# A hybrid decoder layer on one core: the order of the first weight splits and of the memory tokens' load

## Chip, core and metric

The kernel runs on one core of one Trainium2 chip. The metric is the device time of one execution in microseconds, less is better; the figure for the kernel before is the median of 3 runs. Times inside the trace count from the start of the span of one profiled execution.

## What is computed

One layer (DEPTH = 1) for one sequence of 256 tokens of width 1024, with 256 memory tokens, followed by a final norm. Cut to its frame, the reference is:

```python
xn = rmsnorm(h, norm_mix_g[l])
proj = xn @ w_in[l]                       # (256 x 1024) @ (1024 x 2632)
q, k, v, iq, ik, iw, u, qm = jnp.split(proj, split_points, axis=-1)
y_attn = dsa_attention(q, k, v, iq, ik, iw)              # top 64 keys by the index scores
y_pool = multiscale_pool(u, pool_w_group[l], pool_scale[l])
y_mem = memory_attention(qm, rmsnorm(mem, mem_norm_g[l]), w_mem_kv[l])
gates = jax.nn.sigmoid(xn @ w_gate[l] + b_gate[l]).reshape(B, S, N_BRANCHES, D)
merged = (gates[:, :, 0] * (y_attn @ w_proj_attn[l]) + gates[:, :, 1] * (y_pool @ w_proj_pool[l])
          + gates[:, :, 2] * (y_mem @ w_proj_mem[l]))
h = h + merged @ w_out[l]
h = h + moe(rmsnorm(h, norm_ffn_g[l]), ...)              # top 4 of 32 experts, clamped SwiGLU
return rmsnorm(h, norm_final_g)
```

All arrays are float32.

## The kernel before

The program is written engine by engine: each engine has one block of code, its instructions run in the order in which they stand there, and semaphores tie the engines together. It has two long stages. The front computes projections, attention, pooling, gates and the output projection; its weights come in 17 blocks, most of 1024 x 512 (2 MB), in the order of `FRONT` (A, IQ, Q, K, V, QM, KV, six gate blocks, ...), through a ring of four places. The second stage streams the 32 experts' weights in pieces of 2 MB through eleven places. Block A holds 656 columns: index keys, index weights and the pooling input. Block IQ holds the index queries.

Most products of the front are taken in three passes with split operands: a high part, rounded on ScalarE, and a low part, the difference to the exact value. For weights this is done in units: two of a block's eight 128-row chunks at a time, four units to a block, so A is units 0 to 3, IQ units 4 to 7, Q units 8 to 11. For each unit

- ScalarE's `split(u)` (its instruction is line 597) waits until the unit slot is free, for the first unit of a block also until the block has landed, and writes the high part `unit_hi`;
- GpSimd (line 564) subtracts and writes the low part `unit_lo`. It does nothing else in this stage;
- TensorE (`project`, its matmuls are line 1239) waits for the low part and runs 12 matmuls: two chunks, two halves of the tokens, three passes.

There are three unit slots, so `split(u)` from unit 3 on waits for the matmuls of unit `u - 3`.

The input is scaled by VectorE, transposed by TensorE (line 1220) in four pairs of chunks `("xT", j)`, and evicted by ScalarE (line 618) in eight quarters of 256 columns, two for each j, as the high part `xT_hi`; VectorE takes the low part `xT_lo` of each (line 854). Unit j of block A needs both parts of pair j.

ScalarE's order at the start: squares and root of the input; the evictions of pairs 0 and 1; unit 0; the evictions of pairs 2 and 3; units 1, 2, 3 and 4; then a wait for the memory tokens, their two squares (line 579) and their root; then units 5 to 10 without other work between.

SyncE issues the loads, and its order is the order of the queue: the input, block A, the rope table, the memory tokens (1 MB, line 477), IQ, Q, K, nine small constants, V, and from there on each block when the low parts of the block that it overwrites are done (line 474). Behind the last output block it moves 24 short rows of biases (lines 508 and 509), and then the experts' first pieces (line 493).

Of the kernel before, what the change touches and what calls it, by code (L numbers as in the profile page):

```python
# [182 lines left out]
def hybrid_layer_kernel(nc, x, mem, w_in, w_gate, w_proj_attn, w_proj_pool, w_proj_mem, gains, pool_w_group,  # L183
# [3 lines left out]
    with ctx:  # L187
# [231 lines left out]
        def rows(w):  # L419
            return w.rearrange("(k p) n -> p k n", p=P)  # L420
# [16 lines left out]
        def both_arrived(eng):  # L437

            block_arrived(eng, "PA")
            n = FRONT.index("PPM")  # L440
            eng.wait_ge(got_block[n % RING_SLOTS], 16 * (n // RING_SLOTS + 2))
# [4 lines left out]
        def rounds_of(eng):  # L446
            return nc.values_load(rounds_i[0:1, 0:1], engines=[eng.engine], min_val=1, max_val=MAX_ROUNDS)

        @block.sync
        def _(sp):  # L450
            for b in range(B):
                sp.dma_start(h_s[:, b, :], x[0, b * P:(b + 1) * P, :]).then_inc(got_x[b], 16)
            win = rows(w_in[0])
            wgt = rows(w_gate[0])
            src = {"A": [(win[:, :, C_IK:C_QM], 0)], "IQ": [(win[:, :, C_IQ:C_IK], 0)], "Q": [(win[:, :, C_Q:C_K], 0)],
                   "K": [(win[:, :, C_K:C_V], 0)], "V": [(win[:, :, C_V:C_IQ], 0)], "QM": [(win[:, :, C_QM:IN_W], 0)],
                   "KV": [(rows(w_mem_kv[0]), 0)], "PA": [(rows(w_proj_attn[0]), 0)],
                   "PPM": [(rows(w_proj_pool[0]), 0), (rows(w_proj_mem[0]), 2048)],
                   "O0": [(rows(w_out[0])[:, :, 0:512], 0)], "O1": [(rows(w_out[0])[:, :, 512:1024], 0)]}
            for g in range(6):  # L460
                src[f"G{g}"] = [(wgt[:, :, 512 * g:512 * (g + 1)], 0)]
            for n, name in enumerate(FRONT):
                if n >= RING_SLOTS:
                    before_it = FRONT[n - RING_SLOTS]
                    if before_it in LAST_SPLIT:
                        sp.wait_ge(lo_ready, LAST_SPLIT[before_it])
                    else:
                        sp.wait_ge(bank_filled, LAST_USE[before_it])
                for ap, at in src[name]:
                    k, cols = ap.shape[1], ap.shape[2]  # L470
                    s = (n % RING_SLOTS) * RS + at
                    dst = ring[:, s:s + k * cols].rearrange("p (k n) -> p k n", n=cols)

                    sp.dma_start(dst, ap).then_inc(got_block[n % RING_SLOTS], 16)
                if name == "A":
                    sp.dma_start(rope[:], rope_c.rearrange("(b p) c -> p b c", p=P)).then_inc(got_rope, 16)
                    sp.dma_start(mem_s[:], mem.rearrange("a (b p) d -> p (a b) d", p=P)).then_inc(got_mem, 16)
                if name == "K":
                    consts = [(iota[:], iota_c), (before_f[:], before_c), (causal[:], causal_c), (fold[:], expert_c),
                              (pool_a, pool_c.rearrange("(b p) g t -> p b g t", p=P)),  # L480
                              (wg_s[0:HD], pool_w_group[0].rearrange("(j h) c d -> h c j d", h=2)[0]),
                              (wg_s[HD:P], pool_w_group[0].rearrange("(j h) c d -> h c j d", h=2)[1]),
                              (br_s[:, 0, :], b_router.to_broadcast([P, NE])), (br_s[:, 1, :], b_router.to_broadcast([P, NE]))]
                    for dst, s in consts:
                        sp.dma_start(dst, s).then_inc(got_const, 16)

            def load(e, n, slot):

                if n < UP_PIECES:
                    src_w = w_up[bass.ds(e, 1), n, :, :].rearrange("a p n -> (a p) n")  # L490
                else:
                    src_w = w_down[bass.ds(e, 1), n - UP_PIECES, :, :].rearrange("a p n -> (a p) n")
                sp.dma_start(wslot[slot], src_w).then_inc(got_piece[slot], 16)


            last = {n % RING_SLOTS: name for n, name in enumerate(FRONT)}

            def load_over(name):

                for q in range(RING_SLOTS):  # L500
                    if last[q] == name:
                        load(0, q, q)

            sp.wait_ge(bias_split, 1)
            for i in range(3):
                for q in range(4):
                    rows_of, row = slice(NE * q, NE * (q + 1)), slice(NE * i, NE * (i + 1))
                    sp.dma_start(b_part[row, 512 * q:512 * q + 512], b_split[i][rows_of, 0:512]).then_inc(got_parts, 16)
                    sp.dma_start(b_part[row, UP_W + 256 * q:UP_W + 256 * q + 256], b_split[i][rows_of, 512:768])\
                      .then_inc(got_parts, 16)  # L510
            sp.wait_ge(bank_filled, FILLED["o", PAIRS - 1])
            load(1, 0, 6)
            sp.wait_ge(act_emptied, EMPTIED["gate", 3 * KC - 1])
            load(1, 2, 8)
            load(1, 4, 10)
            sp.wait_ge(lo_ready, LAST_SPLIT["P"])
            load_over("PA")
            load_over("PPM")
            sp.wait_ge(got_parts, 24 * 16)
            sp.wait_ge(merged_lo_ready, KC)  # L520
            load(1, 1, 7)
            for name in ("O0", "O1"):
                sp.wait_ge(lo_ready, LAST_SPLIT[name])
                load_over(name)
            sp.wait_ge(bank_filled, FILLED["out", B - 1, 1])
            for q in range(4, 6):
                load(0, q, q)
            sp.wait_ge(bank_filled, FILLED["part", B - 1])
            sp.wait_ge(scaled, 4 * B)
            load(1, 3, 9)  # L530

            def load_group(g, first):

                e0, n_group = g
                for m in range(first, GROUP * PIECES):
                    sp.wait_ge(piece_used, n_group * (GROUP * PIECES) + PIECE_BEFORE[m] + 1)
                    load(e0 + m // PIECES, m % PIECES, SLOT_OF[m])

            load_group((0, 0), WSLOTS)
            with sp.Fori(1, NE // GROUP) as g:  # L540
                load_group((g * GROUP, g), 0)
            sp.wait_ge(route_done, 1)
            rounds = rounds_of(sp)
            with sp.If(rounds > 1):
                with sp.Fori(1, rounds) as r:
                    with sp.Fori(0, NE // GROUP) as g:
                        load_group((g * GROUP, r * (NE // GROUP) + g), 0)
            sp.wait_ge(glu_done, NE * rounds)
            sp.dma_start(gf_bc, norm_final_g.to_broadcast([P, D])).then_inc(got_late, 16)
            for n in range(2 * B):  # L550
                b, cols = n // 2, slice(n % 2 * 512, n % 2 * 512 + 512)
                sp.wait_ge(g_final, n + 1)
                sp.dma_start(out[0, b * P:(b + 1) * P, cols], fin[:, b, cols]).then_inc(stored, 16)
            sp.wait_ge(stored, 16 * 2 * B)
# [12 lines left out]
        def _(act):  # L567
# [18 lines left out]
            def split(u):  # L586

                if u >= UNIT_SLOTS:
                    which, value = unit_read(u - UNIT_SLOTS)
                    act.wait_ge({"unit_used": unit_used, "bank_filled": bank_filled}[which], value)  # L590
                if u == 0 or UNITS[u][0] != UNITS[u - 1][0]:
                    if UNITS[u][0] == "P":
                        both_arrived(act)
                    else:
                        block_arrived(act, UNITS[u][0])
                src, hi, _ = unit_views(u)
                nc.scalar.activation(hi, src, ACT.Copy).then_inc(hi_ready, 1)  # L597
# [12 lines left out]
                return bank(name)  # L610


            act.wait_ge(dve_emptied, EMPTIED["gains"])
            for j in range(4):
                t = empty(("xT", j))
                for c in range(2):
                    k = 2 * j + c
                    ins = nc.scalar.activation(xT_hi[:, k, :], t[:, c * S:(c + 1) * S], ACT.Copy, scale=gT[:, k:k + 1])
                ins.then_inc(xT_hi_ready, 1)
                if j == 1:  # L620
                    split(0)
            for u in range(1, 4):
                split(u)
            split(4)
            act.wait_ge(got_mem, 16)
            squares_of(mem_s, 8, 0)
# [1041 lines left out]
```

## Time and profile before

| | us |
|---|---|
| median of 3 runs (1165.15 to 1165.49) | 1165.3 |
| the profiled execution | 1163.97 |
| its span | 1162.2 |
| TensorE busy with matmuls | 1101.0 (95%) |
| VectorE busy | 353.0 (30%) |
| ScalarE busy | 234.6 (20%) |
| GpSimd busy | 146.8 (13%) |
| moved by DMA | 444.25 MB, 382 GB/s over the span |

The shares are means over stages with different limits: the front, up to some 235 us, reads 41 MB in its first 200 us, the experts' stage streams over 400 MB. The granted TensorE clock is at its full level in nearly all of the span. PE stands for TensorE's matmuls, PEld for its weight loads, DVE for VectorE, ACT for ScalarE, POOL for GpSimd, SP for SyncE, and a name with q (SPq) for an engine's instruction queue.

### The profile page before, as it was taken

The page shows a single profiled execution, that of the slowest core. Times are in us where ns is not written, and L with a number is a line of the kernel's source. Part 1 is how long each engine was busy: PE and PEld are TensorE (multiplying, and loading weights), DVE is VectorE, ACT ScalarE, POOL GpSimd, SP SyncE. Part 2 cuts the span into 40 slices and gives each one's busy share as a digit, 9 for nine tenths or more (in the row PEclk, how much of TensorE's full clock was granted, in tenths as well). Part 3 has the DMA queues.
Part 4 walks back from the last instruction along what each step waited for, and adds up shares of the span by engine and source line. Part 5 has one row for each costly group of instructions (what it writes and reads, how often), then busy time and mean ns, then how long its engine had stood idle before and what let it go on. Part 6 is the DMA issues. An engine that isn't in the chain of part 4 may idle for free.

```text
span 1162.2 us, 14372 instructions
## 1 busy us (share of the span) xinstructions
PE 1101.0 (95%) x5720; PEld 507.0 (44%) x5720; DVE 353.0 (30%) x762; ACT 234.6 (20%) x429; POOL 146.8 (13%) x67
## 2 busy tenths in 40 slices
PE   8999999999999999999999999999989999989996
PEld 7889999843333333333333333333333333333332
DVE  4586565432222222222222212222222222222222
ACT  5454554421111111111111111111111111111112
POOL 5862667600000000000000000000000000000000
PEclk9999999999999999999999999999999999999999
DMA  9764446999999999999999999999999999999994
GB/s 354 243 207 145 145 146 219 430 426 400 429 426 429 426 430 424 428 427 427 429 427 427 427 426 429 426 429 427 428 427 427 428 426 429 426 429 427 427 427 178
DMA packets 50284, 444.25 MB, mean 382 GB/s; under 512 B 6138, under 2 KB 9644, under 8 KB 25644
## 3 DMA queue, kind: packets, MB, share of 16 engines
q1 hardware_dynamic: 48448, 442.17, 91.2%
q10 hardware_dynamic: 1772, 1.14, 0.4%
q8 instruction: 51, 0.84, 0.3%
q14 instruction: 13, 0.11, 0.0%
HBM read 441.66 MB, written 1.05 MB: 381 GB/s over the span
## 4 chain that ended last, share of the span: by engine, by line
PE 59%; DMA 33%; DVE 4%; ACT 2%; issue 1%; POOL 0%; SPq 0%; DVEq 0%; ACTq 0%
PE psum L1565 23%; DMA ring<-in_w_up 18%; PE psum L1239 14%; DMA gm_area<-in_w_up 14%; PE psum L1601 12%; PE psum L1516 3%; DVE gate_area L1164 1%; DVE gate_area L1168 1%; DVE gate_area L1162 1%; PE psum L1588 1%; ACT gate_area L803 1%; PE psum L1574 1%; PE psum L1314 1%; PE psum L1336 1%; PE psum L1386 0%
## 5 line engine op out<-in xcount | busy, mean ns | idle before, releaser
L1565 PE MATMUL psum<-ring,gate_area 128*64 128x512 f32 x1152 | 263.7, 599 | 20.8 <-DMA ring<-in_w_up 13.3
L1133 DVE TENSOR_TENSOR h_s<-psum,h_s 128x512 f32<-128x512 f32 x132 | 82.0, 683 | 422.7 <-PE psum L1516 422.7
L1565 PEld LDWEIGHTS psum<-ring,gate_area 128*64 128x64 f32 x1152 | 80.2, 137 | 190.7 <-issue 157.8
L564 POOL TENSOR_TENSOR unit_lo<-ring,unit_hi 128x1024 fp32r<-128x1024 f32 (+1 forms) x62 | 146.3, 2367 | 76.9 <-ACT unit_hi L597 76.8
L797 ACT ACTIVATE gate_area<-gate_area 128x512 f32<-128x512 f32 x32 | 20.1, 630 | 526.4 <-DVE gate_area L1160 526.4
L1601 PE MATMUL psum<-ring,gate_area 128*64 128x512 f32 x512 | 116.8, 595 | 4.0 <-ACT gate_area L803 4.0
L1160 DVE TENSOR_SCALAR gate_area<-psum 128x512 f32<-128x512 f32 x32 | 22.1, 692 | 272.1 <-PE psum L1574 272.1
L597 ACT ACTIVATE unit_hi<-ring 128x1024 fp32r<-128x1024 f32 (+1 forms) x62 | 64.0, 1037 | 50.0 <-PE psum L1239 49.0
L1516 PE MATMUL psum<-pT_s,gate_area 64*128 64x512 f32 x264 | 65.6, 615 | 0.7 <-ACT pT_s L807 0.7
L1565 PE MATMUL psum<-gm_area,gate_area 128*64 128x512 f32 x256 | 59.5, 596 | 6.2 <-DMA gm_area<-in_w_up 6.2
L1601 PEld LDWEIGHTS psum<-ring,gate_area 128*64 128x64 f32 x512 | 35.3, 136 | 68.9 <-issue 59.3
L807 ACT ACTIVATE pT_s<-psum 128x512 f32<-128x512 f32 x32 | 19.1, 598 | 221.7 <-PE psum L1601 221.7
L1497 PE MATMUL psum<-xn_area,gate_area 128*64 128x512 f32 x264 | 62.3, 592 | 0.7 <-DVE gate_area L1105 0.7
L1239 PE MATMUL psum<-xT_hi,unit_hi 128*128 128x256 f32 x208 | 60.3, 290 | 0.0
L1239 PE MATMUL psum<-xT_hi,unit_lo 128*128 128x256 f32 x208 | 58.8, 283 | 0.0
L1239 PE MATMUL psum<-xT_lo,unit_hi 128*128 128x256 f32 x208 | 58.8, 283 | 0.0
L1565 PE MATMUL psum<-qe_area,gate_area 128*64 128x512 f32 x192 | 43.4, 594 | 2.2 <-DMA qe_area<-in_w_up 2.2
L1565 PE MATMUL psum<-xv_area,gate_area 128*64 128x512 f32 x192 | 43.5, 595 | 0.3 <-DMA xv_area<-in_w_up 0.3
L1516 PEld LDWEIGHTS psum<-pT_s,gate_area 64*128 64x128 f32 x264 | 22.7, 186 | 43.2 <-issue 41.7
L1239 PEld LDWEIGHTS psum<-xT_hi,unit_hi 128*128 128x128 f32 x208 | 39.8, 191 | 3.8 <-issue 2.0
L1239 PEld LDWEIGHTS psum<-xT_lo,unit_hi 128*128 128x128 f32 x208 | 39.8, 191 | 0.0
L1239 PEld LDWEIGHTS psum<-xT_hi,unit_lo 128*128 128x128 f32 x208 | 39.8, 191 | 0.0
(241 smaller groups left out, 1237.1 us busy)
## 6 DMA issues: line engine op xcount, KB each, us to landing
ring<-in_w_up SPq DMA_DIRECT2D x72, 2048.0 KB, 34.9
ring<-in_w_down SPq DMA_DIRECT2D x32, 2048.0 KB, 36.5
gm_area<-in_w_up SPq DMA_DIRECT2D x16, 2048.0 KB, 37.3
qe_area<-in_w_up SPq DMA_DIRECT2D x12, 2048.0 KB, 35.9
xv_area<-in_w_up SPq DMA_DIRECT2D x12, 2048.0 KB, 35.0
pl_area<-in_w_down SPq DMA_DIRECT2D x8, 2048.0 KB, 38.6
my_area<-in_w_up SPq DMA_DIRECT2D x8, 2048.0 KB, 37.8
qe_area<-in_w_down SPq DMA_DIRECT2D x8, 2048.0 KB, 35.6
```

What stands on the lines that cost most here:

```text
L564: nc.gpsimd.tensor_tensor(lo, src, hi.bitcast(F32), ALU.subtract).then_inc(lo_ready, 1)
L597: nc.scalar.activation(hi, src, ACT.Copy).then_inc(hi_ready, 1)
L797: nc.scalar.activation(sig, glu, ACT.Sigmoid, scale=ALPHA).then_inc(sig_ready, 1)
L803: nc.scalar.activation(actT, psum[:, ACT_BANK, :].rearrange("p (q c) -> p q c", c=P), ACT.Copy)\
L807: nc.scalar.activation(y_s, psum[:, DOWN_BANK, :], ACT.Copy).then_inc(y_ready, 1)
L1133: nc.vector.tensor_tensor(h_s[:, b, cols], psum[:, BACK_BANKS[j], :], h_s[:, b, cols], ALU.add).then_inc(added, 1)
L1160: nc.vector.tensor_scalar(glu, psum[:, 0, :], LIMIT, None, ALU.min).then_inc(glu_ready, 1)
L1239: ins = nc.tensor.matmul(t, lhs[a], rhs[b], start=(first and n == 0), stop=(last and n == 2))
L1497: ins = nc.tensor.matmul(psum[hf * SLOTS:(hf + 1) * SLOTS, XE_BANK, :], sel_slot[:, b, :], xn2[:, b, hf * 512:hf * 512 + 512], start=(b == ...
L1516: nc.tensor.matmul(psum[:, BACK_BANKS[j], :], putT[part, b, :], y_s[part, :], start=True, stop=True).then_inc(put_done, 1)
L1565: ins = nc.tensor.matmul(psum[lo:lo + SLOTS, c, :], lhsT, w[:, at:at + 512], start=(k == 0), stop=False)
L1601: ins = nc.tensor.matmul(psum[c * SLOTS:(c + 1) * SLOTS, DOWN_BANK, :], lhsT, w[:, at:at + 512], start=(f == 0), stop=(f == KC - 1))
```

## The change

ScalarE does unit 0 ahead of the evictions of the input, as soon as block A has landed. The evictions of pairs 0 and 1 follow, then unit 1, the evictions of pair 2, unit 2, the evictions of pair 3, unit 3 and unit 4. SyncE issues the load of the memory tokens behind block IQ instead of ahead of it. Nothing is added or removed: the instructions and the bytes are the same, and only their order on the two engines differs. The wait for the gains' copy, ahead of the evictions, stays with the evictions.

```diff
--- before.py
+++ after.py
@@ -474,6 +474,7 @@
                     sp.dma_start(dst, ap).then_inc(got_block[n % RING_SLOTS], 16)
                 if name == "A":
                     sp.dma_start(rope[:], rope_c.rearrange("(b p) c -> p b c", p=P)).then_inc(got_rope, 16)
+                if name == "IQ":
                     sp.dma_start(mem_s[:], mem.rearrange("a (b p) d -> p (a b) d", p=P)).then_inc(got_mem, 16)
                 if name == "K":
                     consts = [(iota[:], iota_c), (before_f[:], before_c), (causal[:], causal_c), (fold[:], expert_c),
@@ -610,6 +611,7 @@
                 return bank(name)
 
 
+            split(0)
             act.wait_ge(dve_emptied, EMPTIED["gains"])
             for j in range(4):
                 t = empty(("xT", j))
@@ -617,10 +619,9 @@
                     k = 2 * j + c
                     ins = nc.scalar.activation(xT_hi[:, k, :], t[:, c * S:(c + 1) * S], ACT.Copy, scale=gT[:, k:k + 1])
                 ins.then_inc(xT_hi_ready, 1)
-                if j == 1:
-                    split(0)
-            for u in range(1, 4):
-                split(u)
+                if j == 1 or j == 2:
+                    split(j)
+            split(3)
             split(4)
             act.wait_ge(got_mem, 16)
             squares_of(mem_s, 8, 0)
```

## Rows read from the trace of the kernel before

**Rows 1.** The page, chain that ended last: shares by engine.

```profile
PE 59%; DMA 33%; DVE 4%; ACT 2%; issue 1%; POOL 0%; SPq 0%; DVEq 0%; ACTq 0%
```

**Rows 2.** Stretches: length, busy of PE, PEld, DVE, ACT, POOL; clock, DMA share, GB/s.

```profile
9.70:26.00 16.30, 12.50 (x75) 10.95 (x74) 7.62 (x21) 12.10 (x21) 12.12 (x7) 1.00 1.05 389
26.00:233.00 207.00, 206.96 (x1450) 184.38 (x1448) 131.23 (x282) 104.34 (x193) 134.23 (x56) 1.00 0.61 222
196.00:1136.00 940.00, 893.76 (x4320) 330.39 (x4318) 224.18 (x482) 124.29 (x223) 24.36 (x11) 1.00 1.00 426
```

**Rows 3.** All waits of TensorE from 26 to 233 us: total, times, longest.

```profile
PE psum L1239 <- POOL unit_lo L564: 0.8, 1, 0.8
```

**Rows 4.** All waits of SyncE's queue from 150 to 200 us.

```profile
SPq L474 <- POOL unit_lo L564: 27.1, 2, 13.6
```

**Rows 5.** Timeline of SyncE: start, us, instruction; first expert weights.

```profile
194.01 0.58 SPq L493 DMA_DIRECT2D qe_area<-in_w_up  x1
```

**Rows 6.** Chain in order of time, 0 to 40 us: start, us, what.

```profile
13.88 2.03 PE psum L1239 x12
...
18.09 1.06 ACT unit_hi L597
...
22.59 2.87 POOL unit_lo L564
...
25.51 8.48 PE psum L1239 x36
```

**Rows 7.** Timeline of ScalarE, 0 to 30 us; in brackets idle time before.

```profile
9.88 1.57 ACT L618 ACTIVATE xT_hi<-psum,gT 128x256 fp32r<-128x256 f32 x4 [2.36 <-PE psum L1220]
11.32 0.77 ACT L597 ACTIVATE unit_hi<-ring 128x656 fp32r<-128x656 f32 x1
11.96 1.58 ACT L618 ACTIVATE xT_hi<-psum,gT 128x256 fp32r<-128x256 f32 x4
...
19.06 1.04 ACT L579 ACTIVATE gate_area<-mem_s 128x1024 f32<-128x1024 f32 x1
...
21.47 2.00 ACT L597 ACTIVATE unit_hi<-ring 128x1024 fp32r<-128x1024 f32 x2
...
28.58 1.06 ACT L597 ACTIVATE unit_hi<-ring 128x1024 fp32r<-128x1024 f32 x1 [2.73 <-PE psum L1239]
```

**Rows 8.** Timeline of SyncE, first loads: block A, memory tokens, blocks IQ, Q, K.

```profile
1.66 0.44 SPq L474 DMA_DIRECT2D ring<-in_w_in  x1
...
2.76 0.88 SPq L477 DMA_DIRECT2D mem_s<-in_mem  x1
3.68 10.14 SPq L474 DMA_DIRECT2D ring<-in_w_in  x3
```

**Rows 9.** DMA issues, KB, us to landing: A, tokens, IQ, Q (from 4.7 us).

```profile
ring<-in_w_in SPq DMA_DIRECT2D x1, 1312.0 KB, 8.0
mem_s<-in_mem SPq DMA_DIRECT2D x1, 1024.0 KB, 9.6
ring<-in_w_in SPq DMA_DIRECT2D x1, 2048.0 KB, 14.1
ring<-in_w_in SPq DMA_DIRECT2D x1, 2048.0 KB, 18.6
```

**Rows 10.** Timeline of GpSimd: low parts of unit 0 and unit 4.

```profile
12.16 1.57 POOL L564 TENSOR_TENSOR unit_lo<-ring,unit_hi 128x656 fp32r<-128x656 f32 x1 [11.21 <-ACT unit_hi L597]
...
19.23 2.41 POOL L564 TENSOR_TENSOR unit_lo<-ring,unit_hi 128x1024 fp32r<-128x1024 f32 x1 [0.24 <-ACT unit_hi L597]
```

**Rows 11.** Timeline of VectorE: low parts of the input's eight quarters.

```profile
10.82 1.66 DVE L854 SCALAR_TENSOR_TENSOR xT_lo<-psum,gT,xT_hi 128x256 fp32r<-128x256 f32 x4 [1.65 <-ACT xT_hi L618]
12.91 1.66 DVE L854 SCALAR_TENSOR_TENSOR xT_lo<-psum,gT,xT_hi 128x256 fp32r<-128x256 f32 x4 [0.43 <-ACT xT_hi L618]
```

**Rows 12.** Timeline of TensorE: first matmul of unit 4, first of unit 5.

```profile
21.79 0.47 PE L1239 MATMUL psum<-unit_hi,xT_hi 128*128 128x512 f32 x1
...
25.51 0.50 PE L1239 MATMUL psum<-unit_hi,xT_hi 128*128 128x512 f32 x1 [0.76 <-POOL unit_lo L564]
```

## The prediction

> **What bounds the kernel now.** I read the chain that ended last first: by engine it is matmul work and weight transfers, and every other engine together is under a tenth [rows 1]. The view by stretches then says where each of the two rules. From 26 to 233 us, the projections, attention and gates, TensorE is busy 206.96 of 207 us; from 196 to 1136 us, the experts' weights, the DMA engines are full all the time at 426 GB/s; from 9.7 to 26 us neither holds, TensorE works 12.50 of 16.30 us [rows 2]. So the holes the change can reach are those before 26 us, and a hole that goes there counts at the end if everything behind it moves with it.
>
> It does move. After 26 us TensorE waits once, for 0.8 us at 25.51, and then not at all until 233 us [rows 3]; so the front is one rigid piece that starts with that matmul. The weight stream hangs on the same piece: SyncE waits up to 13.6 us for GpSimd's low parts of a gate block before it may issue the last output block [rows 4], and behind that block and a row of small loads it issues the first expert weights at 194.01 [rows 5]. GpSimd's units are in turn paced by ScalarE's, and those by TensorE's use of the three unit slots. No absolute time stands in that line. The start of the stream therefore moves with the front, and as the stream has no spare bandwidth, the end moves with its start.
>
> What sets 25.51? The chain from the start, in order of time: evictions of the transposed input, matmuls of the first block A from 13.88, the split of IQ's first unit (unit 4) at 18.09, and, after ScalarE's work on the memory tokens, GpSimd's low part of unit 5 at 22.59, which took 2.87 and released TensorE at 25.51 [rows 6]. The memory tokens stand between: ScalarE has their two squares from 19.06, and only behind these and the root comes the split of unit 5, at 21.47 [rows 7]. That is 2.41 us from squares to split, and another 4.04 from the split to 25.51. Nothing in that 6.45 us tail is changed, and none of it waits for TensorE. **So the question is only when the squares start.** Now it is when ScalarE is done with the split of unit 4; the tokens have been there since 2.76 + 9.6 = 12.36 us [rows 8, 9].
>
> **Part 1: the units between the evictions.** Now ScalarE idles 2.36 us until 9.88, then evicts four quarters at (11.32 - 9.88) / 4 = 0.36 us each, does unit 0 at 11.32, and four more quarters from 11.96; units 1 to 3 come behind these [rows 7]. With the change unit 0 waits for block A alone, which lands at 1.66 + 8.0 = 9.66 [rows 8, 9]. It starts there and holds ScalarE for 11.96 - 11.32 = 0.64 us. That adds a wait with the evictions queued behind it: they begin at 10.3 instead of 9.88, so 0.4 us later, and VectorE's low parts of the input and TensorE's matmuls wait for these.
> GpSimd gets unit 0 after 0.77 us, at 10.5, needs 1.57 [rows 10] and is done at 12.1. The first two quarters end at 11.1; VectorE's two low parts take 1.66 / 4 each [rows 11] and end at 12.1 as well. TensorE starts block A about 12.25 instead of 13.88, 1.6 us earlier.
> Then: two more quarters to 11.8, unit 1 to 12.5, GpSimd with it 12.6 to 14.2, and TensorE takes unit 1 at 14.3, as unit 0's 2.03 us [rows 6] end. Unit 2 follows two quarters at 13.1 and is lowered by 15.8; unit 3 needs unit 0's slot and goes at about 14.5, lowered by 17.4. Both are there before TensorE needs them at 16.3 and 18.2.
> At the same price unit 1 is used up at 14.3 + 2.03 = 16.35 instead of 18.07, and unit 4 may be split from then if its block is there. With 19.06 - 18.09 = 0.97 us for that split ScalarE would come to the squares at 17.35 instead of 19.06. **By this part alone the squares move by 1.7 us.**
>
> **Part 2: the memory tokens behind block IQ.** The transfers of SyncE's queue land in the order of issue: A 9.66, tokens 12.36, IQ 3.68 + 14.1 = 17.78, Q at some 4.7 + 18.6 = 23.3 [rows 8, 9]. The two that are exchanged take 12.36 - 9.66 = 2.70 us (with the small rope table) and 17.78 - 12.36 = 5.42 us. IQ then lands at 9.66 + 0.2 + 5.4 = 15.3, and the tokens where IQ landed before, 17.78, since the same bytes have passed by then. SyncE's issue of the tokens, 0.88 us, moves behind IQ's; both are issued long before the engines reach them, and Q and what follows has the same bytes ahead of it as before, so these cost nothing. Without this part IQ's 17.78 would hold unit 4 and eat nearly all of part 1; with it the block is 1 us early at 16.35.
> What is late next is the tokens: ScalarE is there at 17.35, they land at 17.78. **The squares start at 17.78 and move by 19.06 - 17.78 = 1.28 us**, not 1.7; 0.4 us of part 1 goes into the new wait, behind which the splits of units 5 and on are queued. Unit 4's matmuls don't take its place: with its low part done by 17.5 + 2.41 = 19.9 [rows 10] and 25.51 - 0.76 - 21.79 = 2.96 us of matmuls [rows 12] it ends at 22.9, before unit 5's 24.2.
> A bound for the landing: from 9.7 to 26 us the engines moved 389 GB/s [rows 2]; 1 MB at block A's whole pace instead of the tokens' own is within 0.3 us. Hence 1.0 to 1.6, and by the limit of ScalarE no more than 1.7.
> The Trainium skill ("DMA: Bandwidth & Descriptors", Specifications) gives a ceiling of 435 GB/s for the fabric and some 358 GB/s as a core's share of HBM. By the first, an estimate, the exchanged 3.1 MB would be in by 17.1 and ScalarE would decide, gain 1.7; by the second, the limit that speaks against this change, the tokens would land at 18.6 and leave 0.4. The trace's 389 lies between, and I keep to it.
>
> **The sum.** 1.3 us earlier at 25.51 and, all being rigid, at the end. The profiled execution was 1163.97 us with a span of 1162.2; it would become 1162.7. The median of the runs shown is 1165.3, 1.3 above that execution, and it is the one I subtract from: 1164.0. Blocks that don't move: the next that could hold ScalarE is Q, in at 23.3 while its first split is at 28.58 [rows 7] and would be at 27.3; later ones are issued when slots come free, so they move along.
>
> **Rivals.**
> 1. The tokens come early enough, and ScalarE's own order decides: gain 1.7, 1163.6. For it: 0.4 us of wait is little, and transfer times can shift that much. Against: the sum of bytes before them.
> 2. The gain is real at 25.51 but does not reach the end, because the stream has a start or a pace of its own: 1165.3. For it: from 196 us the DMA engines are full [rows 2]. Against: the line of waits to 194.01 above.
> 3. The tokens come later, but before 19.06, being behind a block in 2 KB pieces: at 18.6, gain 0.4, 1164.9.
> 4. **Slower:** the tokens share the engines with block Q, which is issued right behind them, in place of going ahead of it. From a landing of 19.06 on each microsecond is a microsecond lost, since splits 5 and on wait behind the squares; at worst they land with Q at 23.3: 4.2 lost, 1169.5. Against: tokens and IQ landed 5.4 us apart now, though issued 0.9 apart, so one went before the other.
> 5. VectorE's low parts of the input now run beside GpSimd's unit 0, and if they exclude each other they wait until 12.1 and TensorE starts at 13.0: unit 1 is used up 0.75 later, squares 18.1, gain 1.0, 1164.3. Against: four of them took 1.66 at 10.82, ahead of GpSimd's work for the most part, and 1.66 again at 12.91 beside it [rows 10, 11].
> The Trainium skill ("SBUF — State Buffer", SBUF: two separate sides) has such a lock, for VectorE instructions with both inputs in SBUF; these have one in PSUM, so by that rule, too, there would be no wait, as the trace has it.
>
> **How the numbers follow.** My forecast, 1164.0, has 0.70; its own range is 1163.6 to 1164.4. Rival 1 has 0.10, rival 2 has 0.08, rival 3 has 0.05, rival 4 has 0.04, rival 5 has 0.03. The bounds of the landing and the 0.35 us between the runs of before widen the ends: 1163.1 to 1165.6 holds all but rival 4 and leaves room for what I have not seen. A measurement of this kernel can tell about 0.2%, 2.3 us, from no change. No case gives more than 1.7, so faster by more than that needs something unseen: 0.04. Slower by more is rival 4 past 21.4 us and the unseen: 0.05. Within 0.2%: 0.91.
>
> **What would show it.** In the profile after: unit 0 on ScalarE at 9.7, ahead of all evictions; TensorE's first matmul of A near 12.25; the split of unit 4 near 16.4, released by TensorE and not by a transfer; an idle of 0.4 us before the tokens' squares, released by their transfer, at 17.8; unit 5's matmul at 24.2 with an idle of 1 to 1.5 us before it; first expert weights issued at 192.7; span 1160.9. I am wrong if the squares start elsewhere, if TensorE waits again between 26 and 233 us, or if the issue at 194.01 does not move with unit 5.

## The result and the profile after

| | before | after |
|---|---|---|
| median of the runs (14 each) | 1165.21 us | 1162.84 us |
| lowest and highest | 1163.94 to 1166.46 | 1162.60 to 1163.29 |
| profiled execution | 1163.97 us | 1163.29 us |
| its span | 1162.2 us | 1161.5 us |

The ratio is 0.9981, with a 95% interval of 0.9974 to 0.9988: 2.4 us faster, where 1.3 were forecast and the range ended at 1163.1. The two profiled executions differ by only 0.7 us. So there are two questions: whether the front moved as the prediction says, and where more than a microsecond comes from that the profiled pair does not show. The table has a hint in its line of lowest and highest: the runs of the kernel before spread over 2.5 us, those of the changed kernel over 0.7.

The front first. ScalarE's timeline after, which answers to [rows 7]; line numbers are one or two higher than before:

```profile
9.78 0.75 ACT L598 ACTIVATE unit_hi<-ring 128x656 fp32r<-128x656 f32 x1 [2.15 <-DMA ring<-in_w_in]
10.44 1.55 ACT L620 ACTIVATE xT_hi<-psum,gT 128x256 fp32r<-128x256 f32 x4
11.86 0.76 ACT L598 ACTIVATE unit_hi<-ring 128x656 fp32r<-128x656 f32 x1
...
16.51 1.06 ACT L598 ACTIVATE unit_hi<-ring 128x1024 fp32r<-128x1024 f32 x1 [1.15 <-PE psum L1240]
17.89 1.06 ACT L580 ACTIVATE gate_area<-mem_s 128x1024 f32<-128x1024 f32 x1 [0.32 <-DMA mem_s<-in_mem]
```

Unit 0 goes at 9.78, released by block A, and the evictions 0.6 us later than before; unit 4 is released by TensorE at 16.51; and the squares wait 0.32 us for the tokens and start at 17.89. In TensorE's timeline block A starts after 1.13 us of idle, where it was 2.79; before and then after:

```profile
13.88 0.39 PE L1239 MATMUL psum<-unit_hi,xT_hi 128*128 128x328 f32 x1 [2.79 <-DVE xT_lo L854]
```

```profile
12.33 0.39 PE L1240 MATMUL psum<-unit_hi,xT_hi 128*128 128x328 f32 x1 [1.13 <-DVE xT_lo L855]
```

The DMA issues of block A, IQ and the tokens, with KB and us to landing, answer to [rows 9]:

```profile
ring<-in_w_in SPq DMA_DIRECT2D x1, 1312.0 KB, 8.1
...
ring<-in_w_in SPq DMA_DIRECT2D x1, 2048.0 KB, 12.5
...
mem_s<-in_mem SPq DMA_DIRECT2D x1, 1024.0 KB, 14.1
```

From their issues at 1.66, 2.76 and 3.76 they land at 9.8, 15.3 and 17.9. In the chain, in order of time, the tokens' transfer now stands where the evictions and the split of unit 4 stood [rows 6]:

```profile
3.76 14.11 DMA mem_s<-in_mem
...
17.89 2.20 ACT gate_area L580 x4
...
20.11 0.30 ACT st L584
20.41 0.96 ACT unit_hi L598
...
21.44 2.87 POOL unit_lo L565
...
24.35 8.48 PE psum L1240 x36
```

Unit 5 is at 24.35 instead of 25.51, 1.16 us earlier. All waits of TensorE from 24 to 233 us, the issue of the first expert weights, and the stretches, in that order, answer to [rows 3, 5, 2]:

```profile
PE psum L1240 <- POOL unit_lo L565: 1.2, 1, 1.2
```

```profile
192.66 0.58 SPq L494 DMA_DIRECT2D qe_area<-in_w_up  x1
```

```profile
9.70:26.00 16.30, 13.74 (x81) 11.99 (x80) 8.87 (x21) 12.08 (x21) 13.27 (x7) 1.00 1.05 391
26.00:233.00 207.00, 206.96 (x1454) 184.68 (x1453) 130.55 (x287) 105.36 (x193) 132.71 (x56) 1.00 0.62 225
196.00:1136.00 940.00, 891.79 (x4312) 328.92 (x4312) 223.13 (x480) 123.52 (x221) 23.62 (x10) 1.00 1.01 427
```

TensorE has 1.24 us more of work before 26 us, there is one wait behind it and no other, and the stream starts 1.35 us earlier. The 0.7 us between the two spans is this shift less what the rest of the one profiled execution took more than that of the other: from the first expert weights to the end it is 1161.5 - 192.66 = 968.8 us after and 1162.2 - 194.01 = 968.2 before. The profiled execution after is also the slowest of its fourteen; why, no run shows.

### The profile page after: what moved, and what is told of

Read it like the earlier page. It is cut to its first block, busy times and chain, and to the rows that moved or that the text cites. A ratio compares the mean times of both kernels' runs of the same rounds, so it can differ in the third digit from the quotient of the medians.

```text
span 1161.5 us, 14372 instructions
## 1 busy us (share of the span) xinstructions
PE 1099.6 (95%) x5720; PEld 506.2 (44%) x5720; DVE 352.8 (30%) x762; ACT 234.5 (20%) x429; POOL 146.4 (13%) x67
## 4 chain that ended last, share of the span: by engine, by line
PE 58%; DMA 34%; DVE 4%; ACT 2%; issue 1%; SPq 0%; POOL 0%; DVEq 0%
PE psum L1566 22%; DMA ring<-in_w_up 18%; DMA gm_area<-in_w_up 14%; PE psum L1240 14%; PE psum L1602 13%; PE psum L1517 3%; DVE gate_area L1169 1%; DVE gate_area L1165 1%; DVE gate_area L1163 1%; DMA mem_s<-in_mem 1%; PE psum L1589 1%; ACT gate_area L804 1%; PE psum L1575 1%; PE psum L1315 1%; PE psum L1337 1%
```

## Experiments

Two explanations of the missing microsecond were put against each other. Theory A: it sits in the expert stage, whose pauses vary. Theory B: the kernel before loses it to a lower TensorE clock behind the idle in front of block A, in most executions but not in the profiled one. A third one, C, was that the two medians come from different occasions. Each ratio below is to executions of the kernel before that ran side by side on the same chip. Where its interval touches 1, the count of executions in the two groups (heaps) described next says more than the ratio.

**The kernel before against itself**, no edit.

> The kernel before, unchanged, against itself: how far its executions spread, and a second profile of it. The front of the changed kernel moved by 1.17 us (unit 5's first matmul 25.51 to 24.35), the medians by 2.37. Theory A (the 1.2 us carry over one to one, the rest sits in the expert stage, whose pauses vary from execution to execution): ratio 1.000, span of this profile anywhere between 1162 and 1164, unit 5 at 25.5. Theory B (TensorE's 2.8 us idle ahead of block A costs the kernel before some 1.2 us more in most executions, by a lower clock behind it, but not in the one profiled): this profile may show a granted clock under full level between 10 and 40 us, and unit 5 or the front's end later than before.

Median 1164.21, ratio 0.9999 (0.9990 to 1.0008). The spread is no drift between occasions: side by side with it on one chip, 33 executions of the same kernel fall into two heaps, 13 from 1163.8 to 1164.4 and 18 from 1165.0 to 1165.5, with two in between. Of this run's own 11 executions six lie in the lower heap, four in the upper and one between, so the median depends on how the executions fall: 1164.2 here and 1165.0 there for one and the same kernel. This one's profile, of an execution of 1163.98, shows nothing that the first one doesn't.

**The units' order alone.** To the changed kernel:

```diff
                 if name == "A":
                     sp.dma_start(rope[:], ...).then_inc(got_rope, 16)
-                if name == "IQ":
                     sp.dma_start(mem_s[:], ...).then_inc(got_mem, 16)
```

> The units' new order alone; the memory tokens stay ahead of block IQ. IQ lands at 17.8 and holds the split of unit 4, which was at 18.09, so the tokens' squares start at 18.75 and unit 5's first matmul is at 25.2. Theory A: 0.3 us gained, 1164.9. Theory B: the idle ahead of block A is as short as in the changed kernel, so 1.2 us more is gained, 1163.7.

Median 1163.74, 1163.59 to 1164.10, ratio 0.9992 (0.9983 to 1.0001), and one heap. The chain and TensorE's first matmul of block A:

```profile
3.68 14.05 DMA ring<-in_w_in
...
17.81 1.06 ACT unit_hi L597
18.87 2.08 ACT gate_area L579 x4
...
25.21 4.85 PE psum L1239 x20
```

```profile
12.23 0.39 PE L1239 MATMUL psum<-unit_hi,xT_hi 128*128 128x328 f32 x1 [1.17 <-DVE xT_lo L854]
```

Block IQ holds the split of unit 4 as forecast, and unit 5 gains 0.3 us. The time is what theory B says and 1.2 us below theory A: none of its 11 executions is in the upper heap, where 18 of the 33 beside it are, although the front moved by only 0.3. Theory C is not needed: here the extra 1.2 us shows with both kernels run on one occasion.

**The tokens' place alone.** To the kernel before:

```diff
                 if name == "A":
                     sp.dma_start(rope[:], ...).then_inc(got_rope, 16)
+                if name == "IQ":
                     sp.dma_start(mem_s[:], ...).then_inc(got_mem, 16)
```

> The tokens' place in the queue alone; the units stay in the old order. The tokens land at 17.8, before the squares' 19.06; nothing else waits for them, so squares at 19.06 and unit 5 at 25.5. Theories A and B: no change, 1165.2 (within 0.3).

Median 1165.49, 1163.92 to 1166.65, ratio 1.0008 (0.9999 to 1.0017): both heaps (three executions and eight), nothing gained. In its chain the squares and unit 5 stand where they stood:

```profile
19.23 2.09 ACT gate_area L580 x4
...
25.59 4.62 PE psum L1240 x19
```

**Block A early, unit 5 late.** To the changed kernel, with one of the tokens' two squares taken twice, three squares in all:

```diff
             act.wait_ge(got_mem, 16)
-            squares_of(mem_s, 8, 0)
+            link(squares_of(mem_s, 8, 0))
+            link(squares_of(mem_s, 8, 0))
             link(squares_of(mem_s, 8, 1))
```

> The changed kernel with one of the tokens' two squares taken twice on ScalarE, some 1.1 us, so that unit 5's first matmul comes back to about 25.5, while block A still starts at 12.25. Theory A: the end comes back with unit 5, 1164.0 to 1165.2, near the kernel before. Theory B: only the 1.2 us of the shift are lost and the short idle ahead of block A keeps its 1.2 us, 1164.0. Theory C (the medians of the two kernels are from different occasions and the true gain is 1.2): as the kernel before on the same chip.

Median 1165.62, 1163.98 to 1165.79, ratio 1.0005 (0.9996 to 1.0014). By its median this spoke for theory A and against B; but it has heaps of its own, three executions from 1164.0 to 1164.4, where B put all of them, and eight from 1165.5 to 1165.8. Its profile shows one of the eight, of 1165.56, and there the clock is seen. Its waits of TensorE from 24 us, two stretches, and the first expert weights:

```profile
PE psum L1241 <- POOL unit_lo L565: 2.4, 1, 2.4
```

```profile
20.00:26.00 6.00, 3.45 (x15) 2.59 (x15) 4.24 (x13) 4.40 (x8) 3.35 (x3) 1.00 1.05 387
26.00:32.00 6.00, 6.00 (x21) 4.74 (x20) 4.75 (x7) 1.06 (x1) 4.85 (x3) 0.72 1.00 351
```

```profile
195.87 0.58 SPq L494 DMA_DIRECT2D qe_area<-in_w_up  x1
```

I had closed one idle and opened another: TensorE now waits 2.4 us between units 4 and 5, and right behind that its granted clock is 0.72 of full, a mean of its two levels of 2.4 and 1.2 GHz. Unit 5 is at 25.54 as in the kernel before, the 36 matmuls from there in the chain take 10.09 us instead of 8.48, and the expert weights are 1.9 us late against 194.01. So B had the cause, but not its place: an idle of 2.4 us further on did it too.

**The idle of the kernel before filled with work that no one reads.**

```diff
             transposes("xT", xn_area, scaled, 1)
+            keep_busy(psum[:, 7, :], 10)
```

> The kernel before, with ten idle-fillers (matmuls of ones into a free PSUM bank, 2.3 us) between the transposes of the input and block A, where TensorE idles for 2.8 us. Nothing that anyone waits for moves: block A at 13.9, unit 5 at 25.5, and no transfer. Theory B (the kernel before runs in two groups, near 1164.0 and near 1165.2, and the upper one is a lower TensorE clock that follows the idle in front of block A): only the lower group is left, median 1164.0, spread under 0.7. Theory A (the two groups come from pauses in the expert stage): both groups stay, median 1164.0 to 1165.2, spread 1.5.

Median 1164.22, 1163.89 to 1164.52, ratio 0.9993 (0.9984 to 1.0002), one heap of 11, the lower one. The 22 executions of the kernel before beside it: seven from 1163.7 to 1164.5, fifteen from 1165.0 to 1166.5. Two of its stretches, TensorE's busy time first:

```profile
9.70:14.00 4.30, 3.87 (x35) 3.68 (x33) 2.49 (x7) 3.87 (x10) 1.58 (x1) 1.00 1.03 395
14.00:20.00 6.00, 5.75 (x37) 5.54 (x38) 0.83 (x3) 3.49 (x5) 5.26 (x4) 1.00 1.05 387
```

Nothing was made earlier by that (unit 5 is at 25.76), and the upper heap, 15 of 22 beside it, is gone. This is theory B alone.

**The new idle of the kernel with three squares filled.**

```diff
+                    if name == "IQ" and j == 1:
+                        keep_busy(psum[:, 1, :], 9)
                     hi, lo = next_unit()
```

> The kernel with the square taken twice, and nine fillers (2.1 us) between units 4 and 5, where its TensorE idled for 2.4 us and its clock was at the lower level for 3.4 us right behind, in the profiled execution. Unit 5 stays at 25.5. Theory B: the upper group near 1165.7 is gone, median 1164.0. Theory A: it stays, 1165.6.

Median 1164.31, 1164.09 to 1164.41, ratio 0.9993 (0.9984 to 1.0002): the upper heap of the unfilled kernel, eight of 11, is gone, the same again from the other side. Its wait and the stretch that had 0.72:

```profile
PE psum L1241 <- POOL unit_lo L565: 0.4, 1, 0.4
```

```profile
26.00:32.00 6.00, 6.00 (x27) 4.95 (x27) 5.93 (x3) 1.54 (x2) 6.00 (x3) 1.00 1.02 358
```

**The kernel before in its upper heap**, no edit.

> The kernel before once more, for a profile of its other group. Theory B: if this execution is near 1165.2, its granted clock is at the lower level somewhere between 13 and 40 us and the experts' first weights are issued 1.2 to 1.8 us later than 194.0; if it is near 1164.0, it is as the profile shown. Theory A: the first weights are issued at 194.0 in either.

This execution took 1165.24 us. TensorE's first matmul of block A, the stretch behind it, the chain there and the first expert weights:

```profile
13.89 0.39 PE L1239 MATMUL psum<-unit_hi,xT_hi 128*128 128x328 f32 x1 [2.80 <-DVE xT_lo L854]
```

```profile
14.00:20.00 6.00, 6.00 (x30) 6.00 (x31) 0.59 (x2) 2.29 (x4) 4.75 (x3) 0.72 1.05 387
```

```profile
13.89 5.38 PE psum L1239 x24
...
19.30 1.06 ACT unit_hi L597
```

```profile
195.25 0.58 SPq L493 DMA_DIRECT2D qe_area<-in_w_up  x1
```

The same stretch of the execution that the prediction was read from:

```profile
14.00:20.00 6.00, 5.88 (x38) 5.64 (x39) 0.57 (x2) 3.48 (x5) 5.50 (x4) 1.00 1.05 386
```

With the same idle ahead, 2.80 against 2.79 us, the granted clock is 0.72 in one and 1.00 in the other. The first 24 matmuls take 5.38 us where they took 4.2, the split of unit 4 comes at 19.30 instead of 18.09, the stream starts at 195.25 instead of 194.01, and the end is 1165.24 - 1163.97 = 1.27 us later. One 1.2 us all the way through. Of the ten profiles, the two of executions from an upper heap, this one and that of the kernel with three squares, show the lower clock between 9.7 and 38 us; the other eight have 1.00 there.

The Trainium skill ("TensorE: Matmul & The Clock Gate", Part 1: The HAM clock gate) says that an idle TensorE falls back to half its clock, and that the watch over it runs on its own and does not start with the kernel. With the first the trace agrees: 0.72 behind the idle. The second would fit 0.72 in one execution and 1.00 in another for the same work, but no run here tests it.

Ahead of the idle the two executions are not quite alike. TensorE's first 22 matmuls that no one reads, which the kernel has at its start, took 4.37 us here and 4.97 there, so that it idled 0.80 instead of 0.20 us ahead of the transposes. Whether that has a part in it, no run shows; the changed kernel's profile has 0.73 us there and no fall.

**Unit 5 ahead of the tokens.** To the changed kernel:

```diff
             split(4)
+            split(5)
             act.wait_ge(got_mem, 16)
...
-            for u in range(5, 11):
+            for u in range(6, 11):
```

> The changed kernel with the split of unit 5 ahead of the memory tokens' squares, so that unit 5 no longer waits behind the tokens. If the tokens' landing is what set unit 5, unit 5's matmuls follow unit 4's without a hole, at 22.9 instead of 24.35, and 1.4 us more are gained: 1161.4. If unit 6, now behind the squares, takes its place (its low part collides with VectorE's scaling of the tokens), the hole is at 25.7 and the gain under 1.4 by its length. No idle of TensorE over 1.2 us is left, so by theory B there is one group only, spread under 0.7.

Median 1161.46, 1161.17 to 1161.74, one heap of six, ratio to the kernel before 0.9967 (0.9955 to 0.9979). The chain and the first expert weights:

```profile
14.50 5.63 PE psum L1241 x36
20.13 0.13 issue
20.26 11.12 PE psum L1241 x48
```

```profile
191.03 0.58 SPq L494 DMA_DIRECT2D qe_area<-in_w_up  x1
```

Unit 5 follows unit 4 without a hole, and unit 6 does not take its place. The stream starts 1.6 us before that of the changed kernel, and the median is 1.4 us below. What held unit 5 in the changed kernel was its place behind the tokens and their squares, and that was worth 1.4 us, as expected.

## Why the prediction was right and where it was wrong

**Right: the front.** The units, the tokens and what sets unit 5 came out as worked out: unit 0 at 9.78 (9.7 forecast), block A at 12.33 (12.25), unit 4 at 16.51 (16.35), tokens landing at 17.9 (17.78), the shift of unit 5 1.16 us (1.28). 0.1 of the difference is the transfers, which landed that much later in this execution: block A at 1.66 + 8.1 = 9.76, where it was 9.66. The tail from squares to unit 5 was 24.35 - 17.89 = 6.46 us, where 6.45 were forecast. That the tokens and not ScalarE decide was right (the idle of 0.32 us), and so was the share of the two parts: alone the units give 0.3 at unit 5 and the tokens nothing.

**Right: the way to the end.** TensorE waits nowhere from unit 5 to 233 us, and the stream's start moves along, by 1.35 us in the profiled pair (0.2 more than unit 5; why, no run shows) and by 1.24 in the pair of the kernel before with itself. Rival 2 is out: 1.2 us at unit 4 were 1.27 at the end. So are rivals 3 to 5: the tokens landed at 17.9, with the bytes ahead of them, and neither at 18.6 nor with Q; and VectorE's low parts ran from 11.37 beside GpSimd's unit 0, which ended at 12.18, at the same 1.66 us for four. The span was forecast as 1160.9; the profiled execution has 1161.5, and the median of all fourteen is 1161.05.

By the two bandwidths of the Trainium skill ("DMA: Bandwidth & Descriptors", Specifications) the tokens would, by the prediction's two estimates, have landed at 17.1 or at 18.6. They came at 17.9, at 391 GB/s over the stretch, so here the trace's own rate was the one to use.

**Wrong: the step from the profiled execution to the median.** The prediction noted that the median was 1.3 us above the profiled execution and subtracted the shift from the median, as if the 1.3 were a fixed difference. It was not. The profiled execution was one of the minority in which the clock held; the median belonged to the others, of which the one profiled lost 1.2 us between 14 and 20 us. With the idle ahead of block A cut from 2.8 to 1.1 us, no time of the changed kernel shows that loss: 14 of 14 lie within 0.7 us. The sum should have started from the lower heap, whose 28 executions have a median of 1164.0: less the 1.3 forecast that is 1162.7, less the 1.16 measured at unit 5 it is 1162.9. The measured median is 1162.84.

With that the sentence that no case could give more than 1.7 us was wrong as well: a shorter idle of TensorE has a second worth, and the prediction priced the idle only as time until the next matmul. Its rows show the granted clock at 1.00 [rows 2], and it took that for all executions.

What stays open: what lets the clock fall in some six of ten executions of the kernel before (48 of 80 are in the upper heap) and not in the others. The traces show it fall behind idles of 2.8 and of 2.4 us, and not behind 1.1 to 1.2; between these nothing was tried. Four executions near 1166.5, two of the kernel before and two of the kernel with the tokens' place alone, lie above both heaps, and no profile shows one.

## What to carry to other kernels

Before a trace is used for a sum, hold its own time against the median and the spread of the runs. A difference as large as the effect in question is a term of the sum: find its cause, or take another profile of the same kernel until one shows it. And price an idle of TensorE twice, once as the time until it goes on and once as the risk to the clock of the work behind it; matmuls that no one reads, put into the hole, leave the first cost and take away the second, so they tell the two apart.

## What the runs showed of the hardware

An idle of 2.8 us in front of block A cost the kernel before 1.2 us more in most executions, and nothing in the rest; in the profiled one of them the granted clock was 0.72 over the six microseconds behind it. Both kinds of execution occur on each of the two chips of the experiments, with the same program and the same loads. An idle of 2.4 us further on, between units 4 and 5, did it too, and there it cost more: 10.09 - 8.48 = 1.6 us over the 36 matmuls behind it, and 1.9 us at the start of the stream. Work in the hole removed the loss in all 22 executions of the two kernels with a filled hole.
